# One pass of 392 columns in place of two: gathering the rows of both expert tables in a Trainium2 decoder kernel

### What does this kernel compute?

```
q    = x @ wq                                  # 8 heads x 2 halves of 128
s    = q . keys                                # 128 scores per half
i,j  = top 16 of each half; 256 sums; top 16 of these -> 16 experts a head
idx  = i * 128 + j                             # 128 experts per token
gate = softmax(the 16 best sums)
act  = gelu(x . u_tab[idx])                    # u_tab: 16384 x 1024
y    = sum over the 128 of gate * act * v_tab[idx]
```

### What does the change do?

- Table U is laid out as 128 tiles of 512 KB. In the mixer DVE turns every tile from feature-major to expert rows (`turn_tile`, a DVE transpose of 32x32 blocks, 128x1024 elements): GpSimd loads a tile into one of two buffers and stores two turned tiles by four DMAs into a DRAM table `u_rows` (`turning`). 28 tiles are turned between the 16 convolutions, 20 behind them, 22 around the additions of the output projection, 34 during the query projection and 24 during the choice of block 0.
- Tokens 0 to 127 (block 0) use no pass over U: GpSimd gathers for each of 128 slots a row of `u_rows` and a row of V, DVE takes the dot product with the token (`dot`), ACT the gelu of two slots (`dot_gelu`), DVE adds the weighted V row (`weigh`, four slots later). Ten row buffers, six in the arena and four in the ring.
- Tokens 128 to 519 share one pass over U of 392 columns, in four PSUM banks; ACT applies gelu to all of it and SP stores it to `hidden`.
- The scores of all five blocks are computed before the first tile. DVE's choice is cut into 73 steps a block, each beginning with a settle; 4.5 steps of blocks 1 to 4 follow each slot up to slot 64, then 1.5 one-hot quads a slot up to slot 108.
- The V pass runs alone: the dense part of the hidden products is loaded back (W, 528 KB a group), gated and multiplied. It has four PSUM banks. Tokens 128 to 255 have hidden numbers picked and V rows gathered as before, 4 slots at a time.

```diff
-NG = KEYS // GRP
-PICKED, DENSE = 256, T - 256
+GRP, NG = 1, KEYS
+TG = 4
+NTG = KEYS // TG
+TT = 128
+SIDE, DENSE = 392, 264
-BLOCKS = [(PICKED + 88 * i, 88) for i in range(3)] + [(128 * i, 128) for i in range(2)]
+AB = 8
+BLOCKS = [(0, 128)] + [(256 + 88 * i, 88) for i in range(3)] + [(128, 128)]
 NBLK, ND = len(BLOCKS), 3
+STEPS = 73
+PIECES = (NBLK - 1) * STEPS
+PAIRS, NROW = 5, 10
+LAG = 4
+SG = 4
+NSG = SLOTS // SG
+TURN_IN, TURN_OUT, TURN_QUERY = 48, 22, 34
+def pieces_due(s):
+    if s < 65:
+        return min(PIECES, -(-9 * (s + 1) // 2))
+    return min(PIECES + NQ, PIECES + 3 * (s - 64) // 2)
...
+def tile_of(s):
+    if s < 65:
+        return int(13 + 1.125 * s)
+    if s < 109:
+        return int(86 + 0.757 * (s - 65))
+    return int(119 + 0.484 * (s - 109))
...
+EXP_AT = {9: 0} | {tile_of_piece((m - 1) * STEPS + 62) + 1: m for m in range(1, NBLK)}
+TURN_AT = {tile_of_piece(m * STEPS) + 3: m for m in range(1, ND + 1)}
+GELU_AT = {g: tile_of(2 * g + 1) + 2 for g in range(SLOTS // 2)}
+QUADS_FROM = 88
...
-    return NSG if n == NG - 1 else max(0, min(NSG, int((28.7 * (n + 1) - 16.0) / 26.8)))
+    return NSG if n == NTG - 1 else 0 if n <= ROWS_AT else int((n - 1) * 1.07)
...
-                load_u(0, 0)
-                load_u(1, 1)
-                for j in range(NG):
+                    sp.dma_start(U[j % 2], u_tab[l, TG * j:TG * j + TG].rearrange("i p k e -> p i k e")).then_inc(ld_u[j % 2], 16)
...
+                load_u(0)
+                sp.wait_ge(q_s, NBLK * (l + 1))
+                load_u(1)
+                for j in range(NTG):
                     b = j % 2
-                    sp.wait_ge(m_pick, (n0 + j + 1) * GRP)
-                    load_u((j + 2) % NG, b)
-                    sp.wait_ge(m_cp, (n0 + j + 1) * GRP)
+                    sp.wait_ge(m_h, (n0 + j + 1) * TG)
+                    if j + 2 < NTG:
+                        load_u(j + 2)
+                    sp.wait_ge(m_gelu, (n0 + j + 1) * TG)
                     sp.dma_start(hidden[l][j], h_buf[b].rearrange("p e t -> p (e t)")).then_inc(h_out[b], 16)
...
+                for i in range(NTG):
+                    n, b = n0 + i, i % 2
+                    if i > 1:
+                        sp.wait_ge(m_w, (n - 1) * TG)
+                    sp.dma_start(gt[b].rearrange("p n c -> p (n c)"), gate_rows[i]).then_inc(ld_g[b], 16)
+                    if i > 1:
+                        sp.wait_ge(m_y, (n - 1) * KT)
+                    sp.dma_start(W[b], hid_dense[l][i, :, :, SIDE - DENSE:SIDE]).then_inc(ld_p[b], 16)
+                    sp.dma_start(V[b], v_tab[l, TG * i:TG * i + TG].rearrange("i p e d -> p (i e) d")).then_inc(ld_v[b], 16)
...
+                def turning(first, last, bufs):
...
+                    for i in range(first, last):
+                        pool.wait_ge(r_tp, l * KEYS + i + 1)
+                        if i + 2 < last:
+                            pool.dma_start(r_in[i % 2].rearrange("p (k e) -> p k e", k=KT), u_tab[l, i + 2]).then_inc(r_ld[i % 2], 16)
+                        if i % 2:
+                            o = r_out[i // 2 % 2].rearrange("p c (b x) -> p c b x", b=4)
+                            for a in range(4):
+                                pool.dma_start(u_parts[l][i // 2, a], o[32 * a:32 * a + 32]).then_inc(r_st[i // 2 % 2], 16)
+                turning(0, TURN_IN, turn_early)
...
+                pool.wait_ge(yn_m, 9 * (l + 1))
...
+                turning(TURN_IN, TURN_IN + TURN_OUT, turn_late)
...
+                turning(TURN_IN + TURN_OUT, KEYS, turn_late)
...
+                def gather_u(s):
+                    if s >= PAIRS:
+                        pool.wait_ge(e_dot, l * SLOTS + s - PAIRS + 1)
+                    gather(u_rows[l], 0, 0, s, 2 * (s % PAIRS))
+                def gather_v(s):
+                    if s >= PAIRS:
+                        pool.wait_ge(e_sum, 2 * l * SLOTS + s - PAIRS + 1)
+                    gather(v_rows, l * EXPERTS * D, 0, s, 2 * (s % PAIRS) + 1)
...
                 for b in range(2):
-                    pool.wait_ge(h_out[b], 16 * (NG // 2) * (l + 1))
+                    pool.wait_ge(r_st[b], 64 * (KEYS // 4) * (l + 1))
...
+                pool.wait_ge(q_at, 2 * l + 1)
+                for s in range(SLOTS + LAG - 1):
+                    if s < SLOTS:
+                        gather_u(s)
+                    if s >= LAG - 1:
+                        gather_v(s - LAG + 1)
...
+                    pool.wait_ge(h_out[b], 16 * (NTG // 2) * (l + 1))
...
                 def scores(m):
+                    if m > 1:
+                        pe.wait_ge(q_sc, l * NBLK + m - 1)
...
+                def token_rows():
+                    pe.wait_ge(q_sc, l * NBLK + 4)
+                    for k in range(KT):
+                        last = pe.transpose(PS[:, k // 4, (k % 4) * 128:(k % 4 + 1) * 128], hT[:, k, 0:TT], ident)
+                    last.then_inc(x_tp, 1)
...
-                def picked_product(j, e):
-                    i = (l * NG + j) * GRP + e
-                    if i > 1:
-                        pe.wait_ge(m_cp, i - 1)
-                    product(j % 2, e, 2 * (e % 2), slice(0, PICKED)).then_inc(m_pick, 1)
-                def dense_products(j):
-                    pe.wait_ge(ld_u[j % 2], 16 * (l * NG + (NG + j) // 2 + 1))
-                    for e in range(GRP):
-                        dense_product(j, j % 2, e)
+                def product(j, e):
+                    i = j * TG + e
+                    if i > 3:
+                        pe.wait_ge(m_gelu, l * NTG * TG + i - 3)
+                        last = mm(PS[:, i % 4, 0:SIDE], U[j % 2][:, e, k, :], hT[:, k, T - SIDE:T], start=(k == 0), stop=(k == KT - 1))
+                    last.then_inc(m_h, 1)
...
-                scores(0)
-                for j in range(NG):
-                        picked_product(j, e)
-                            scores(SCORES_AT[i])
+                for m in range(NBLK):
+                    scores(m)
+                token_rows()
+                pe.wait_ge(q_sc, l * NBLK + NBLK)
...
-                        if n * KT + d > 1:
-                            pe.wait_ge(m_acc, n * KT + d - 1)
+                        if n * KT + d > 3:
+                            pe.wait_ge(m_acc, n * KT + d - 3)
...
-                dense_products(0)
-                for i in range(NG):
-                    if i + 1 < NG:
-                        dense_products(i + 1)
+                for i in range(NTG):
...
+                for b in range(2):
+                    act.wait_ge(r_st[b], 64 * (l * (KEYS // 4) + TURN_IN // 4))
+                    apart(act)
                 group_loop(7, 8, ACT.Silu, mixin)
...
+                def dense_gelu(j, e):
+                    i = j * TG + e
+                    act.wait_ge(m_h, l * NTG * TG + i + 1)
+                    if l * NTG + j > 1:
+                        act.wait_ge(h_out[j % 2], 16 * (l * (NTG // 2) + j // 2))
+                    A(h_buf[j % 2][:, e, :], PS[:, i % 4, 0:SIDE], ACT.Gelu).then_inc(m_gelu, 1)
...
+                def dot_gelu(g):
+                    act.wait_ge(e_dot, l * SLOTS + 2 * g + 2)
+                    A(dots[:, 2 * g:2 * g + 2], dots[:, 2 * g:2 * g + 2], ACT.Gelu).then_inc(e_act, 1)
...
+                def turn_tile(i, bufs):
+                    r_in, r_out = bufs
+                    b, c = i % 2, i // 2 % 2
+                    dve.wait_ge(r_ld[b], 16 * (l * (KEYS // 2) + i // 2 + 1))
+                    if b == 0 and l * (KEYS // 4) + i // 4 > 0:
+                        dve.wait_ge(r_st[c], 64 * (l * (KEYS // 4) + i // 4))
+                    dve.transpose(r_out[c][:, b, :].rearrange("p (b k j) -> p b k j", b=4, k=KT),
+                                  r_in[b].rearrange("p (k b j) -> p b k j", b=4, k=KT)).then_inc(r_tp, 1)
...
+                        for r in range(i * 7 // 4, (i + 1) * 7 // 4):
+                            turn_tile(r, turn_early)
+                for r in range(28, TURN_IN):
+                    turn_tile(r, turn_early)
...
-                with dve.Fori(0, 2) as g:
+                turned = TURN_IN
+                for g in range(2):
                     own.restart()
+                    for r in range(6 + 2 * g):
+                        turn_tile(turned + r, turn_late)
+                    turned += 6 + 2 * g
...
+                        turn_tile(turned, turn_late)
+                        turned += 1
...
+                for r in range(turned, turned + TURN_QUERY):
+                    turn_tile(r, turn_late)
+                turned += TURN_QUERY
...
+                def choose(m, step):
...
+                    own.settle()
+                    if step == 0:
+                        dve.wait_ge(q_sc, n + 1)
+                    if step < 40:
+                        top_part(s_sb[m], R, range(2 * (step % 8), 2 * (step % 8) + 2), s_top, i_u, step // 8)
...
+                def dot(s):
+                    b = 2 * (s % PAIRS)
```

(45 more changed lines are left out.)

469 lines of the change are left out of this document (226 added, 243 removed).

### What did one profiled run look like?

The page is one execution under the profiler, slowest core; times in us unless marked ns, Lnnn a source line. Parts: engine busy times, 40 slices in busy tenths (PEclk is TensorE's granted clock), DMA queues, the critical chain, the costliest instruction groups (busy, mean ns, idle before and its releaser), DMA issues. The chain is left out here.

```text
span 4655.7 us, 54956 instructions
## 1 busy us (share of the span) xinstructions
PE 4434.6 (95%) x21110; PEld 3791.3 (81%) x21110; DVE 2311.3 (50%) x5109; ACT 688.6 (15%) x1275; POOL 1131.8 (24%) x1094
## 2 busy tenths in 40 slices
PE   8999889999999999999999997999999999999997
PEld 6877678888988878878778776788889888788786
DVE  3332441598524555555543325307976245555554
ACT  1201410111430000000011025001114200000000
POOL 0000000000005566566300000000000156655661
PEclk9988899999999999999999788999999999999998
DMA  2231012355677888888512310223556778878883
GB/s 101 77 116 70 7 52 75 138 181 181 210 255 301 320 313 316 313 317 311 209 64 73 124 52 7 65 93 134 178 192 219 273 291 317 331 308 308 317 327 140
DMA packets 217917, 893.36 MB, mean 192 GB/s; under 512 B 33808, under 2 KB 83056, under 8 KB 192496
## 3 DMA queue, kind: packets, MB, share of 16 engines
q1 hardware_dynamic: 68400, 556.18, 32.6%
q0 software_dynamic: 95360, 287.23, 16.4%
q10 hardware_dynamic: 53952, 47.19, 3.2%
HBM read 805.58 MB, written 84.92 MB: 191 GB/s over the span
## 5 line engine op out<-in xcount | busy, mean ns | idle before, releaser
L695 PE MATMUL PS<-hT,AR 128*128 128x256 f32 (+1 forms) x8192 | 1819.0, 383 | 0.0
L695 PEld LDWEIGHTS PS<-hT,AR 128*128 128x128 f32 x8192 | 1549.9, 190 | 234.6 <-issue 0.2
L753 PE MATMUL PS<-AR 128*128 128x264 f32 x4096 | 937.7, 390 | 53.8 <-DVE xT L1331 53.8
L753 PEld LDWEIGHTS PS<-AR 128*128 128x128 f32 x4096 | 787.8, 193 | 193.6 <-DVE xT L1331 56.3
L482 PE MATMUL PS<-hT,ring 128*128 128x260 f32 x3840 | 892.1, 397 | 10.2 <-DVE hT L1022 10.2
L482 PEld LDWEIGHTS PS<-hT,ring 128*128 128x128 f32 x3840 | 758.6, 198 | 136.1 <-issue 11.8
L432 POOL DMA_INDIRECT AR<-hidden,AR x512 | 497.4, 972 | 1471.5 <-issue 1471.5
L442 POOL DMA_INDIRECT AR<-v_tab,AR x512 | 587.4, 1147 | 547.7 <-DVE AR L1347 354.5
L1347 DVE SCALAR_TENSOR_TENSOR AR<-AR 128x1024 f32<-128x1024 f32 x508 | 652.5, 1284 | 58.6 <-DMA AR<-v_tab,AR 8.9
L1331 DVE TENSOR_TENSOR xT<-xT,PS 128x264 f32<-128x264 f32 x512 | 219.2, 429 | 667.8 <-PE PS L753 667.8
L942 ACT ACTIVATE AR<-PS 128x264 f32<-128x264 f32 x256 | 100.0, 391 | 1610.5 <-PE PS L695 1275.9
(11 more groups left out here) (251 smaller groups left out, 2480.3 us busy)
## 6 DMA issues: line engine op xcount, KB each, us to landing
AR<-u_tab SPq DMA_DIRECT2D x128, 2048.0 KB, 10.2
AR<-v_tab SPq DMA_DIRECT2D x64, 2048.0 KB, 8.9
ring<-w SPq DMA_DIRECT2D x152, 512.0 KB, 3.3
gates<-AR ACTq DMA_DIRECT2D x12, 2816.0 KB, 18.2
AR<-gates SPq DMA_DIRECT2D x64, 528.0 KB, 11.0
hidden<-AR SPq DMA_DIRECT2D x64, 512.0 KB, 11.2
AR<-s_ssd POOLq DMA_DIRECT2D x16, 512.0 KB, 3.8
o_ssd_s<-AR ACTq DMA_DIRECT2D x16, 512.0 KB, 3.0
```

The costliest lines, as they stand in the source:

```text
L695: last = mm(PS[:, bank, 0:cols.stop - cols.start], U[b][:, k, e * 128:(e + 1) * 128], hT[:, k, cols], start=(k == 0), stop=(k == KT - 1))
L753: last = mm(PS[:, 4 + 2 * (d % 2), 0:DENSE], V[b][:, e, d * 128:(d + 1) * 128], W[b][:, e, :], start=(e == 0), stop=(e == GRP - 1))
```

### How long did it take before?

| | |
|---|---|
| median of 3 runs | 4656.37 us (4656.34 to 4656.83) |
| the profiled execution | 4657.35 us, its span 4655.7 us |
| granted TensorE clock, mean over the span | 0.963 |
| PE, DVE, ACT, POOL busy | 95%, 50%, 15%, 24% |
| moved by DMA | 893.36 MB, mean 192 GB/s |

### What happened to the run time?

New time over old: 0.974, so faster.

The changed kernel takes 4541.0 us (median, 4527.9 to 4546.1) against 4656.6 for the kernel before on the same chip (4656.3 to 4661.0): ratio 0.974, 95% interval 0.973 to 0.976. It is faster, by 116 us, where 194 were forecast. Its profiled execution took 4539.7 us.

The account below looks back on a forecast made before the run. PE was taken to bound the kernel. A layer's U part 836 plus V pass 512 gave 1348 against 1467, -119; mixer +22 left -97, two layers -194, from 4657.4 to 4463 us; range 4300 to 4600.

Parts of the forecast that it names:

- the likeliest case: Whole kernel: the forecast itself, 4390 to 4540 us around 4463, chance 0.53.
- PE's 222 us of work a layer: U products: 2048 of 392 columns take 676 us a layer instead of 898, so PE loses 222.
- The mixer: Turning 48 tiles before the second rotary makes PE wait 0 to 40 us a layer; 22 taken.
- the lower end: Mixer: if only the round trip counts, 3.0 us a tile, the tiles end at 247 us and nothing is lost.
- The U part: First scores to V pass: DVE's chain, 120 + 403 + 250 + 61 + 2 = 836 us a layer (768 to 910).
- the lower of my two steps: First 65 slots: a DVE choice step of 0.73 us without settle, 6.0 a slot; with 0.81 it is 6.4.
- the handover of 12 us: Between U and V pass: last hidden store, gates and W loads, issues, gelu and gating cost PE about 12 us.
- PE's own sum: PE by itself: 22 + 676 + 59 + 12 + 456 = 1225 us a layer, at the V pass by 769.
- The V pass: 32 groups of 14.24 us of PE plus stalls from DVE's order, 43 us; 490 to 522 a layer, 512 taken.
- PE as the only bound: Rival: DVE and DMA engines keep up everywhere, 1225 us a layer, 4173 us, up to 4390; chance 0.20.
- Saturation: Rival: DMA engines saturate wherever gathers, turned tiles and loads meet, also in V pass and mixer; 4540 to 4647 us; chance 0.16.
- the slow case: Rival, V pass: gating waits for W landing late, at 11.0 us 320 us more, 4783 us; chance 0.07.

Follow-up runs that it names:

- x1: The changed kernel with four input buffers instead of two for the 48 tiles turned in the mixer, a semaphore each: 4506.8 us, ratio 0.967.
- x5: The changed kernel without turning on the chip; the launch hands the U table a second time, laid out in the turned rows: 4348.1 us, ratio 0.932.
- x2: The changed kernel with the V pass's added rows one by one between DVE's eight adds and the gating behind the fourth: 4442.2 us, ratio 0.953.
- x6: x5 with the V pass order of x2: 4245.4 us, ratio 0.911 to the kernel before.
- x8: The changed kernel with the edits of x1 and x2, and three single-tile input and output buffers for tiles turned after the mixer: 4351.8 us, ratio 0.933.
- x7: The changed kernel with each dot of a gathered U row taken over the first 64 of 1024 columns: 4497.6 us, ratio 0.964.
- x3: The changed kernel with V groups 0 and 1 loaded ahead of the waits for the stores of gates and hidden: 4544.2 us, ratio 0.975.
- x9: The changed kernel with V(0) loaded behind U group 30 and each W load waiting only for its own group's hidden store: 4531.3 us, ratio 0.973.
- x10: x8 with the loosened handover of x9 from the U pass to the V pass: 4355.6 us, ratio 0.934 to the kernel before.
- x12: The changed kernel with 2 KB instead of 4 KB gathered for each U row of block 0: 4534.6 us, ratio 0.973.

### Why was the prediction right, and where it was off?

**The mechanism held, the size only just.** The time lies in the stated range, but 1 us above the 4390 to 4540 of the likeliest case. Of the mechanism these parts came: U products 0.330 us apart in 4096 instructions; DVE's chain as the bound of the U part up to slot 65, with PE idle on ACT's gelu; the V pass held by DVE's order. Of PE's 222 us of work a layer the peer part won 106, the other 116 went into waits, and the mixer gave 49 of the 106 back.

**The mixer is the term that was mis-sized**: 22 forecast, 49 measured, above its upper end (40 where it is worked out, 45 in the sum). Of my two ends the upper one came nearly as written: 34 tiles were turned by 242 us, 4.1 us each beside the ring, and the other 14 took 3.6 each, not 3.2, and ended at 292, not 287. What failed is the lower end, 3.0 us a tile and no stall, and with it the 22 that I took halfway between. I took for it the 3.8 us of an undisturbed load, but the load of a turned tile took 6.0. x1 shows that the round trip of the loads was 18 of the 44 us (38 tiles by 242 us, then 3.2 each); the rest is stores and transfers, with the DMA engines at a share of 1.01 and 380 GB/s up to 240 us and 0.91 after it. Of the 5 us beyond the stall 3 lie right behind it, from 296 to 308 us: the granted clock was 0.50 up to 300, and 8 products of L613 took 3.81 instead of 1.92 us. One was there before the stall, one came later. This term alone is 27 of the 40 us a layer between forecast and result.

**The U part, 836 forecast, 843 measured**, is near for partly wrong reasons. The first dot came at 148, not 120: the choice with its 24 tiles began 16 instead of 14 us behind the scores and took 116 instead of 95, again the upper end that I had worked out (115), since its tiles wait for loads as those of the mixer do; then the first gathered row took 16, not 11. The slots were shorter: 388.6 for 65, 6.0 each, which is the lower of my two steps (0.73, no settle that shows). The 44 slots with one-hots took 232 us where I had put 250 for the transfers: behind 1446 us PE waits for nothing more up to its last U product, so here PE set the pace, with the 233 that I had for it. The last 19 slots and sums took 65 instead of 61, and DVE's chain ends at 1737.5, 833.8 behind the first scores, where it was forecast to end at 834. That is luck: +28 us at the first dot, -14 in the 65 slots, -18 in the one-hots and +4 in the last slots cancel. Then came 9.5 us instead of 2 to the first V product, and the step that failed is here, the handover of 12 us in PE's own sum. PE was through with its U products at 808.8, and the V pass started 34.5 later, when the store of hidden (17 us) and behind it the load of V (16) had landed. I had priced both by a quiet 512 KB load. In the eight kernels that keep SyncE's order and whole rows this gap is 33.8 to 35.0 in the first layer, whatever DVE's chain does; x5 moved the U products by 52 and the gap by 0.2. So PE's own sum should have been 757 + 34 = 791 us and not 769, which is what x5 measures.

**The V pass, 512 forecast, 517.7 measured**, came as derived: stalls of 0.7 to 2.0 us a group, 6.3 and 4.9 behind the two double sums, 39 us in all where 43 were forecast. x2 shows that it was the order, with 54 us a layer to be had. I had put an upper price on transfers, 16.3 us a group, which never came: the DMA engines moved a group in 14.5.

**The rivals.** PE as the only bound was wrong for the change as made, and right once the turned tiles are gone (x5, x6). Saturation is true of more than I had asked of it: the share was 0.98 from 200 to 250 us, 0.95 from 794 to 919 (the tiles of the query projection), 0.96 from 1440 to 1680 and 1.03 to 1.04 from 1680 to 1747. The result lies 1 us inside its range, 4540 to 4647, so this case and the likeliest one were no true alternatives. The V pass, which it also named, is not one of them. W lands in 5.6 us (median), and the slow case didn't come; yet it wasn't free: in the first layer DVE waited for it 0.3 to 1.2 us before 11 of the 28 gatings behind the first four, and the stalls of PE behind these waits are the longer ones, 1.0 to 2.0 us instead of 0.7. The Trainium skill, DMA: Bandwidth & Descriptors, section Where 436 GB/s comes from, lets the memory's side, some 358 GB/s a core, bind. The trace doesn't agree for one core at work: 411 and 403 GB/s in the two windows ahead of the V pass. The Trainium skill, SBUF — State Buffer, section SBUF: two separate sides, warned of GpSimd being shut out. No run here shows it: the gathers of V rows took 1.15 us as before, beside DVE at 64%, and those of U rows 1.30.

**Versions that beat both kernels.** x8, with nothing handed over by the launch: 4351.8 us, ratio 0.933 (0.931 to 0.935). If the launch may lay the table out twice, x6: 4245.4, 0.911.

### What carries over to other kernels?

A transfer that is asked for only when its buffer comes free costs its latency under load, not that of a quiet trace (6.0 us here, not 3.8): price it with the latency beside everything that the change itself adds, and price its stores too. When work is taken from the bounding engine, write for every stretch who ends last next, with the floor of each, since undoing one cause gains only up to the next floor (x5, x7). A sum that comes out right can hold errors that cancel; check its terms. And the work of a helper engine between two that the main engine waits for should be spread between its small steps: the same rows and gatings, one at a time behind the adds, gave 99 us.

### What did the runs show that I had not expected?

One core moved 403 to 413 GB/s at a DMA share of 1.03 to 1.04 over 67 us, where the rows before had 324 GB/s at 0.83. The order in which the loads are issued then moved the gap by little over 3 us at most, to 37.8 (x3) or to 33.1 and 33.2 (x9, x10); fewer bytes took 6.5 away (x12). A stall costs PE more than its length: behind 6.26 us of waiting at 2024 us the group took 16.74 instead of 14.51, with a granted clock of 0.77 from 2024 to 2034; that is part of why x2 gave more than its stalls.
